# Key squares read from SBUF, output weights issued ahead of a state store, block-ones head sums, and output tiles begun inside the last norm

## The diff under test

- The block matrix `headm` (two 64x64 blocks of ones on the diagonal) is loaded as a constant; sums over a head's 64 features use it in one full-size product in place of two 64x64 ones.
- ScalarE's copy of the keys out of PSUM now carries the semaphore that frees the bank, and the square is taken from the copy in SBUF.
- `load(0)`, the first half of the output weights, is issued ahead of the state store of the pair before the last.
- In the pair loop `chunk_products(m + 1, 1)` stands ahead of `head_sums(m + 1, 1)`.
- In the last pair the first late modulation product `ada(0)` stands ahead of the second norm sum; behind that sum stand seven of eight steps of output tiles 4 and 5, in other PSUM banks, and their eighth step after the last piece of tiles 0 to 3. The later products, turns and ScalarE pieces are reordered.

```diff
@@ -125,6 +125,7 @@
         lv1 = cutA(C)
         lvm = cutA(NLEV * C).rearrange("p (l t) -> p l t", l=NLEV)
         id64 = cutA(C)
+        headm = cutA(P)
         scanm = cutA(N)
         omka, nw0, na0 = cutA(KT), cutA(KT), cutA(KT)
         lhid = cutA(N)
@@ -440,6 +441,11 @@
             order = [m for m, _ in MIXED]
             return 4 * (len(order) * (k // 4) + order.index(mu)) + k % 4 + 1
         PARTS = (slice(0, 3 * P), slice(3 * P, N))
+        ahead = {SPL: 3, SPL + 1: 1}
+
+        def first_bank(w):
+
+            return bk[:, ahead[w], 0:T // 2] if w in ahead else pj[:, w // 2 % 2, w % 2, 0:T // 2]
 
         def used(n):
 
@@ -501,8 +507,6 @@
                 sp.wait_ge(s_ada_mm, 1 + m)
                 pair_weights(m)
             for m in range(PAIRS):
-                if m == PAIRS - 1:
-                    load(0)
                 sp.wait_ge(s_pjm, NUSE * m + U_V + 1)
                 ada_group(m)
                 if m == PAIRS - 1:
@@ -514,6 +518,8 @@
                     pair_weights(m + 2)
                 if m == PAIRS - 1:
                     load(1)
+                if m == PAIRS - 2:
+                    load(0)
                 store_state(sp, m)
 
             sp.wait_ge(s_yT, PAIRS)
@@ -572,7 +578,7 @@
                 act.wait_ge(s_x[i], 16)
                 mark(A(R2[:, 4 * i:4 * i + 4, :], R0[:, 4 * i:4 * i + 4, :], ACT.Square), s_sq)
             for name, dst in (("scanm", scanm), ("maskM", maskM), ("lowm", lowm), ("lv1", lv1), ("lvm", lvm),
-                              ("id64", id64)):
+                              ("id64", id64), ("headm", headm)):
                 act.dma_start(dst, d[name]).then_inc(s_mask, 16)
             act.dma_start(ptab[:, :], d["page_table"]).then_inc(s_pt, 16)
             act.dma_start(prow[:, :], d["prow"]).then_inc(s_pt, 16)
@@ -620,8 +626,8 @@
                     act.wait_ge(s_pjm, NUSE * m + U_K + 1)
                     if m == 0:
                         act.wait_ge(s_xm, 3 * KT)
-                    mark(A(two(kT), pjs[1], ACT.Identity))
-                    mark(A(two(sqk), pjs[1], ACT.Square, scale=vecs[:, V_KK, m:m + 1]), s_ra)
+                    then(A(two(kT), pjs[1], ACT.Identity), s_ra)
+                    mark(A(sqk, kT, ACT.Square, scale=vecs[:, V_KK, m:m + 1]))
                 if part == "v":
                     act.wait_ge(s_pjm, NUSE * m + U_V + 1)
                     mark(A(two(vT), pjs[0], ACT.Identity), s_ra)
@@ -787,7 +793,7 @@
             def first_part(i, t):
                 c = slice(HALVES[i].start, min(HALVES[i].stop, T))
                 w = (KT - SPL) * i + t
-                ps = pj[:, w // 2 % 2, w % 2, 0:c.stop - c.start]
+                ps = first_bank(w)
                 act.wait_ge(s_om, w + 1)
                 mark(A(SQ[:, t, c], ps, ACT.Square), s_nq)
                 mark(A(Y[:, t, c], ps, ACT.Identity), s_oa)
@@ -820,11 +826,11 @@
             for t in range(SPL):
                 first_tile(t)
             first_part(0, 4)
-            ada_tiles(0)
+            first_part(0, 5)
             act.wait_ge(s_dd, 1)
             then(A(rsd, bag[:, 1:2], ACT.Ln, bias=GN_EPS))
             mark(A(rsd, rsd, ACT.Exp, scale=-0.5), s_dr)
-            first_part(0, 5)
+            ada_tiles(0)
             act.wait_ge(s_dd, 2)
             for hp in range(2):
                 act.dma_start(ydt[0:HD, hp * HD:(hp + 1) * HD], yd[hp * HD:(hp + 1) * HD]).then_inc(s_ydm, 16)
@@ -1074,9 +1080,7 @@
                     pe.wait_ge(s_rd, 3 * m + 2)
                 x = sqk if which == 0 else tmb
                 for a in range(2):
-                    for h in range(2):
-                        r = slice(h * HD, (h + 1) * HD)
-                        last = mm(pj[r, which, a, 0:HALF], ones[r, 0:HD], x[r, a * HALF:(a + 1) * HALF], start=True, stop=True)
+                    last = mm(pj[:, which, a, 0:HALF], headm, x[:, a * HALF:(a + 1) * HALF], start=True, stop=True)
                 last.then_inc(s_pjm, 1 if m or which else 2)
 
             def turn_v(m):
@@ -1260,10 +1264,7 @@
                 else:
                     pe.wait_ge(s_gna, 2 * m + 1)
                 x = ysq if n else yc
-                for h in range(2):
-                    r = slice(h * HD, (h + 1) * HD)
-                    last = mm(bk[r, 2, :], ones[r, 0:HD], x[r, :], start=True, stop=True)
-                last.then_inc(s_gnp, 1)
+                mm(bk[:, 2, :], headm, x, start=True, stop=True).then_inc(s_gnp, 1)
 
             def turn_state(m):
                 pe.wait_ge(s_Se, (NCH - 1) * (m + 1))
@@ -1297,7 +1298,7 @@
                               ident[:, :])
                 last.then_inc(s_dt, 1)
 
-            pe.wait_ge(s_mask, 96)
+            pe.wait_ge(s_mask, 112)
             for half in range(2):
                 lora_hidden(half)
                 for e in (0, 1):
@@ -1378,8 +1379,8 @@
                 outputs(m, NCH - 2)
                 outputs(m, NCH - 1)
                 if more:
+                    chunk_products(m + 1, 1)
                     head_sums(m + 1, 1)
-                    chunk_products(m + 1, 1)
                 turn_state(m)
                 ada_turn(m)
                 if more:
@@ -1387,19 +1388,19 @@
                 norm_sums(m, 0)
                 if m + 2 < PAIRS:
                     project(m + 2, 0, 0, 2)
-                norm_sums(m, 1)
                 if more:
+                    norm_sums(m, 1)
                     turn_bk(m + 1)
                 if m + 2 < PAIRS:
                     project(m + 2, 0, 2, 4)
 
 
-            pe.wait_ge(s_yT, PAIRS)
-            pe.wait_ge(s_Soa, PAIRS)
-            pe.wait_ge(s_pp, 3 * PAIRS)
             def ada(i):
                 pe.wait_ge(s_ada[i], 32)
-                pe.wait_ge(s_lr, i)
+                if i:
+                    pe.wait_ge(s_lr, i)
+                else:
+                    pe.wait_ge(s_ada_out, ADA_FIRST + PAIRS)
                 w = latew.rearrange("p (k e) -> p k e", k=KT)
                 ada_half(bk[:, 0, :], w, 0)
                 ada_half(bk[:, 0, :], w, 1).then_inc(s_wu, 1)
@@ -1446,16 +1447,21 @@
                 pe.wait_ge(s_nq, NQ_O1 + KT * (i + 1))
                 mm(out, ones[:, :], SQB[:, KT - 1, c], start=False, stop=True).then_inc(s_ns, 1)
 
-            def first_part(i, t):
+            def first_part(i, t, k0=0, k1=KT):
 
                 c = slice(HALVES[i].start, min(HALVES[i].stop, T))
                 w = (KT - SPL) * i + t
                 wt = out_weights(0, 1)[:, :, (t % 4) * P:(t % 4 + 1) * P]
-                pe.wait_ge(s_oa, w - 3)
-                for k in range(KT):
-                    last = mm(pj[:, w // 2 % 2, w % 2, 0:T // 2], wt[:, k, :], R1[:, k, c],
-                              start=(k == 0), stop=(k == KT - 1))
-                last.then_inc(s_om, 1)
+                if w in ahead:
+                    if k0 == 0:
+                        pe.wait_ge(s_Soa, PAIRS)
+                        pe.wait_ge(s_adr, ADA_FIRST + PAIRS)
+                else:
+                    pe.wait_ge(s_oa, w - 3)
+                for k in range(k0, k1):
+                    last = mm(first_bank(w), wt[:, k, :], R1[:, k, c], start=(k == 0), stop=(k == KT - 1))
+                if k1 == KT:
+                    last.then_inc(s_om, 1)
 
             def output_sums(i):
 
@@ -1517,15 +1523,20 @@
                 last.then_inc(s_bm, 1)
 
             ada(0)
+            norm_sums(PAIRS - 1, 1)
+            for t in (4, 5):
+                first_part(0, t, 0, KT - 1)
             early_part(28, 32)
-            first_part(0, 4)
+            for t in (4, 5):
+                first_part(0, t, KT - 1, KT)
+            first_part(0, 6)
+            pe.wait_ge(s_oa, SPL + 2)
             ada_turn(0)
-            for t in range(5, KT):
-                first_part(0, t)
+            first_part(0, 7)
+            ada(1)
+            output_sums(0)
             pe.wait_ge(s_ydm, 32)
             tr(bk[:, 3, 0:HD], ydt[0:HD, :], ident[0:HD, 0:HD]).then_inc(s_ydt, 1)
-            ada(1)
-            output_sums(0)
             first_part(1, 4)
             ada_turn(1)
             pe.wait_ge(s_r1, 1)
@@ -1819,7 +1830,7 @@
                 then(last, s_pp)
                 pool.wait_ge(s_pd, 5 * m + 3)
                 if m == 0:
-                    pool.wait_ge(s_mask, 96)
+                    pool.wait_ge(s_mask, 112)
                 else:
                     pool.wait_ge(s_sc, (NCH - 1) * m)
                 then(G.tensor_tensor(GT, id64.unsqueeze(1).to_broadcast([P, NCH, C]),
@@ -1968,7 +1979,7 @@
                     then(V.tensor_tensor(two(gT[v]), pjs[1] if m else bk[:, 0:2, 0:HALF], two(gT[v]), ALU.mult), s_rd)
                 if part == "cum":
                     dve.wait_ge(s_pa, 4 * m + 1)
-                    dve.wait_ge(s_mask, 96)
+                    dve.wait_ge(s_mask, 112)
                     then(V.tensor_tensor_scan(cum, scanm, sg, 0.0, ALU.mult, ALU.add))
```

(1 more changed line is left out.)

## The computation

```python
kk = heads(k * k_k)
kk = kk / jnp.maximum(jnp.sqrt(jnp.sum(kk * kk, axis=-1, keepdims=True)), 1e-12)
...
S_fin, ys = lax.scan(step, S0.astype(f32), seqs)
y = jnp.moveaxis(ys, 0, 1)
mean = jnp.mean(y, axis=-1, keepdims=True)
var = jnp.mean(jnp.square(y - mean), axis=-1, keepdims=True)
y = ((y - mean) * lax.rsqrt(var + GN_EPS)).reshape(B, T, D) * gn_w.astype(f32) + gn_b.astype(f32)
bonus = jnp.sum(r_h * k_h * r_k.astype(f32), axis=-1, keepdims=True) * v_h
y = (y + bonus.reshape(B, T, D)) * jax.nn.silu(g.astype(f32))
return y.astype(h.dtype) @ w_out, S_fin.astype(S0.dtype), h[:, -1]
```

## Baseline

| what | value |
| --- | --- |
| median of 3 runs | 1039.27 us (1038.73 to 1039.34) |
| the profiled execution's own time | 1040.29 us |
| its span in the profile | 1038.5 us |
| TensorE (PE) busy | 980.1 us, 94% of the span |
| VectorE (DVE) busy | 521.9 us, 50% |
| ScalarE (ACT) busy | 354.7 us, 34% |
| share of the chain that ended last | PE 87%, DVE 5%, DMA 3%, ACT 3% |
| mean granted TensorE clock | 0.976 |

### Profiler output for the unedited kernel

The page is one execution under the profiler, slowest core; times in us unless marked ns, Lnnn a source line. Parts: engine busy times, 40 slices in busy tenths (PEclk is TensorE's granted clock), DMA queues, the critical chain, the costliest instruction groups (busy, mean ns, idle before and its releaser), DMA issues.

```text
span 1038.5 us, 23997 instructions
## 1 busy us (share of the span) xinstructions
PE 980.1 (94%) x10509; PEld 704.2 (68%) x10509; DVE 521.9 (50%) x1008; ACT 354.7 (34%) x733; POOL 88.4 (9%) x146
## 2 busy tenths in 40 slices
PE   3889999999999999999999799999999999999996
PEld 1467767777676777767655478887775777776566
DVE  3985455554655556455565634566203555543106
ACT  2222423324242332334221334423323454444102
POOL 0011010110100111010010110000010001000101
PEclk9698999999999999999999899999999999999989
DMA  8602031220403112040082644016432224433002
GB/s 352 279 2 82 2 119 50 81 88 3 167 2 102 68 62 107 2 167 2 21 316 83 264 188 162 1 41 234 178 124 61 82 104 146 160 113 153 1 1 83
DMA packets 20136, 110.33 MB, mean 106 GB/s; under 512 B 7224, under 2 KB 11968, under 8 KB 13888
## 3 DMA queue, kind: packets, MB, share of 16 engines
q1 hardware_dynamic: 14144, 85.18, 21.9%
q0 software_dynamic: 2304, 20.97, 5.5%
q10 hardware_dynamic: 3584, 2.65, 0.8%
HBM read 102.27 MB, written 5.19 MB: 103 GB/s over the span
## 4 chain that ended last, share of the span: by engine, by line
PE 87%; DVE 5%; DMA 3%; ACT 3%; issue 1%; SPq 1%; ACTq 0%; DVEq 0%
PE pj L1049 22%; PE pj L1515 7%; PE pj L1436 6%; PE pj L1287 3%; PE pj L1609 3%; PE pj L1674 3%; PE bk L978 2%; PE bk L1661 2%; DMA XM<-in_ada 2%; PE pj L1456 2%; PE bk L1170 2%; PE bk L1160 2%; PE bk L1645 2%; PE pj L1693 2%; PE bk L1586 2%; PE bk L1646 2%
## 5 line engine op out<-in xcount | busy, mean ns | idle before, releaser
L1049 PE MATMUL pj<-XM,ring 128*128 128x260 f32 x992 | 256.3, 399 | 2.7 <-DVE R L1976 2.0
L1049 PEld LDWEIGHTS pj<-XM,ring 128*128 128x128 f32 x992 | 178.7, 191 | 41.8 <-issue 11.0
L1515 PE MATMUL pj<-R,ring 128*128 128x256 f32 (+1 forms) x352 | 78.3, 384 | 0.0
L1515 PEld LDWEIGHTS pj<-R,ring 128*128 128x128 f32 x352 | 66.6, 190 | 10.9 <-issue 0.9
L680 ACT ACTIVATE arena<-ring 64x256 f32<-64x256 f32 x80 | 33.2, 415 | 79.1 <-DVE ring L2030 77.8
L2038 DVE TENSOR_TENSOR arena<-arena,bk 128x512 f32<-128x512 f32 x40 | 27.5, 688 | 63.3 <-PE bk L1170 63.3
L2009 DVE TENSOR_TENSOR ring<-bk,arena 128x512 f32<-128x512 f32 x32 | 22.0, 689 | 36.8 <-PE bk L1115 36.2
L919 ACT ACTIVATE arena<-bk,arena 128x128 f32<-128x128 f32 (+3 forms) x32 | 16.9, 528 | 51.2 <-DVE arena L2324 51.2
L2033 DVE TENSOR_TENSOR arena<-bk,arena 128x512 f32<-128x512 f32 x40 | 27.4, 685 | 13.8 <-PE bk L1160 13.8
L1287 PE MATMUL pj<-R,ring 128*128 128x512 f32 x64 | 33.0, 628 | 1.4 <-DMA ring<-in_w_out 1.4
L1436 PE MATMUL pj<-XM,R 128*128 128x384 f32 (+1 forms) x128 | 33.8, 425 | 0.0
(11 more groups left out here) (372 smaller groups left out, 1805.6 us busy)
## 6 DMA issues: line engine op xcount, KB each, us to landing
ring<-in_ada SPq DMA_DIRECT2D x10, 2048.0 KB, 8.3
ring<-in_w_in SPq DMA_DIRECT2D x8, 2048.0 KB, 7.3
XM<-in_ada SPq DMA_DIRECT2D x6, 2048.0 KB, 13.5
ring<-in_b_w_in SPq DMA_DIRECT2D x3, 2048.0 KB, 7.8
ring<-in_w_out SPq DMA_DIRECT2D x2, 2048.0 KB, 8.0
R<-in_xT SPq DMA_DIRECT2D x2, 1040.0 KB, 6.0
R<-in_xT SPq DMA_DIRECT2D x1, 2080.0 KB, 12.5
XM<-in_Sd SPq DMA_DIRECT2D x1, 2048.0 KB, 18.0
```

The lines of the kernel that those rows point to most:

```text
L1049: last = mm(out, w[:, e, k, :], XM[:, e, k, a * HALF:(a + 1) * HALF], start=(k == 0), stop=(k == KT - 1))
L1515: last = mm(pj[:, v // 2 % 2, v % 2, 0:c.stop - c.start], w[:, k, e * P:(e + 1) * P], H1[:, k, c], start=(k == 0), stop=(k == KT - 1))
```

## Expected

The prediction took TensorE to bound the kernel where the change acts. Its terms, 4.5 + 1.4 + 2 - 0.5 = 7.4 us saved, gave 1031.9 us, range 1025.0 to 1036.0.

## On the chip

Change in run time: -0.58%.

| | before | after |
| --- | --- | --- |
| median | 1039.34 us (7 runs, 1038.73 to 1041.13) | 1033.31 us (7 runs, 1032.1 to 1036.66) |
| ratio of the times | 1 | 0.9942, 95% interval 0.9932 to 0.9951 |
| span of the profiled execution | 1038.5 us | 1031.5 us |
| TensorE busy | 980.1 us | 972.4 us |
| mean granted TensorE clock | 0.976 | 0.982 |

The kernel became 0.58% faster, 6.0 us; 1031.9 us was forecast, with a range of 1025.0 to 1036.0.

What follows compares the result with a forecast made beforehand.

Steps and rivals of the forecast that it cites:

- the square of the keys taken from SBUF: First-layer pair loop: LoRA products wait 6.0 us in eight places for ScalarE's square; 4.5 us of it counted as gain.
- The output tiles begun inside the last norm: Last norm: TensorE comes about 7 us forward, a new weight wait of some 7 us returns it; net 0.5 us lost.
- the block ones: Sums over a head's features: some 0.1 us saved on each of 31 sums, cut to 2 us as ends overlap.
- The wait of 1.4 us for the output weights: First output weights: the 1.4 us wait goes, since their load no longer stands behind a state store.
- The chunk products ahead of the head sums: Pair loop: swapping the head sums with the chunk products only changes order; no gain counted.

## Review

### Why the prediction was right, and which terms were off

The main cause of the gain is the square of the keys taken from SBUF. Before, the bank that the LoRA product writes was free only when ScalarE had both copied and squared the keys, and TensorE stood 0.65 us in each pair (1.37 in the first). With the square read from PSUM again, and nothing else altered, the changed kernel took 1039.14 us, and its ratio to the kernel before went from 0.9942 to 0.9986, 4.6 of the 6.0 us (2.5 to 6.8 from end to end of the two intervals). The forecast counted 4.5 us for this. Its reason held: a pair's period went from 59.78 to 60.37 us, so nearly all of the wait comes through, because the exponential that needs the LoRA product moved up with it. That the sizes agree so closely is luck, for the forecast had neither of two things that nearly cancel. In the first pair, with the longer wait, the 32 projection products that follow took 8.97 us at a mean granted clock of 0.81, against 7.28 at 1.00 with the shorter one: 1.7 us that no row of waits shows. And the last pair of the changed kernel lost time to gaps that are told below.

The output tiles begun inside the last norm brought nothing, as forecast. The forecast said that they would carry TensorE some 7 us forward into a new wait of some 7 us for the second late modulation group, and that the product behind it would run slow. Both are there: TensorE waited 6.9 us for the load, and the product took 3.18 us instead of 1.83. With the end of the last pair put back as it was the kernel took 1032.27 us, and the stretch from the last pair's first norm sum to the first tile of the second half of the tokens 33.29 us, against 33.39 in the changed kernel. That the load's place in the queue is the cause is shown by the kernel that issues it ahead of the loads of the second half: the wait vanished, the stretch took 26.21 us, and the kernel 1025.12 us. Between 574 and 591 us the DMA engines move 330 to 474 GB/s in the changed kernel, 408 on the mean, so a load that stands behind some 5 MB must wait its turn. The Trainium skill says in "DMA: Bandwidth & Descriptors", section "Queues, rings and completion order", that descriptors are consumed in ring order on each engine. The trace agrees: the load issued last, at 579.42, landed 13.6 us later, a load of 32 KB issued just ahead of it took 11.3 us, and issued first the same 2 MB landed in 8.0 us, before TensorE asked for them.

The mis-sized term is the block ones, one full-size product in place of two of 64x64 in the sums over a head's features. The forecast put 2 us on 31 such sums, from the comparison of one group of four small products (1.10 us) with one of two full ones (0.86 us). The two rows are not alike: the 1.10 us are a group that stands alone, the 0.86 us the first of three groups in close succession, of which the others took 0.96. With the small ones put back the kernel took 1035.03 us, 1.4 us more with overlapping intervals; a pair's period without a gap was 0.07 us longer, about 0.5 us in seven pairs; and the last pair's two norm sums took 2.03 us with either kind. One reason why the loop gains so little is in the trace: the norm sums there finish sooner, but the next instruction in TensorE's order, the turn of the keys, needs two VectorE products that don't come sooner, and now waits 0.40 us for them in six pairs that had no such wait before or with the small ones.

The wait of 1.4 us for the output weights went, as forecast, but the pair in which it stood did not get shorter by it. From the last LoRA product to the last turn of the state the kernel before took 88.19 us (482.14 to 570.33) and the changed one 89.21 (473.83 to 563.04). There TensorE stood 1.5 us with 30 of 32 small products of one group done, and 0.7 us in another group, both released by nothing in the profile. From start to end these two groups took 2.48 and 2.83 us; groups of their kind without a gap take 0.62 and 1.86, so the gaps cost 2.8 us, and without them this pair would have taken some 86.4 us. The kernel before shows no such gap in its last pair, but 1.2 us of them between 112 and 500 us, where the changed kernel has none. With the small ones put back and the load still early this pair has no gap, and takes 86.46 us (475.38 to 561.84), 1.73 less than before: the 1.4 us are gained where the gaps don't take them back. Whether the early load has to do with the gaps is open; undoing it alone was not tried.

So the sum came out near (6.0 us against 7.4) with the largest term right in its main part, the norm's near zero right, the block ones too high, and the 1.4 us of the output weights hidden in the changed kernel by gaps in the same pair. The two profiles add up as follows. At the last LoRA product the changed kernel is 8.3 us ahead: 0.3 at the first LoRA product, 2.1 in the first pair, 4.6 in six periods, and 1.3 by gaps that only the kernel before has there. In the last pair it loses 1.0, and across the norm nothing. The gaps were in no forecast and cost the changed kernel some 1.5 us on balance (2.8 less 1.3), the block ones fell short by as much, and the clock in the first pair gave 1.7: that the sum came so near is in part luck.

Two parts of the change were not undone alone. The chunk products ahead of the head sums were put down as worth nothing; of the 0.76 us that a period lost, 0.59 go with the square and 0.07 with the block ones, and the 0.10 that are left may be theirs. The load of the block constant was in no sum: TensorE waited 1.6 us for it near the start of the changed kernel's profile, 2.8 with the square from PSUM, and in the other three not at all.

### What to carry to other kernels

When two readers of a PSUM bank stand ahead of the next product into it, let one copy free the bank and feed the second reader from the copy: here it was worth nearly the whole wait, because the reader that moved fell into time in which its engine stood idle. Look at the granted clock of the work behind a wait too: the products behind the longer wait of the first pair took 1.7 us more. Before filling a gap on the bounding engine, look up what the work pulled forward will meet next: if that is a load whose issue hangs on the end of the same gap, the filling is worth nothing until the load moves too. A faster instruction pays only if what stands behind it in the same engine's order is ready sooner as well.

### What the runs showed of the hardware

The granted TensorE clock falls in the wait and stays low for the work behind it. In the changed kernel, around the second late modulation product, by stretches (us, TensorE busy and instructions, granted clock, DMA share, GB/s):

```profile
585.00:593.00 8.00, 1.15 (x6) 0.74 0.90 345
593.00:596.20 3.20, 3.12 (x17) 0.58 0.00 0
596.20:600.00 3.80, 3.80 (x21) 1.00 0.01 4
```

and with its load issued first:

```profile
585.00:587.00 2.00, 2.00 (x18) 1.00 0.69 203
```

After the 6.9 us of idle time the modulation product ran at a mean of 0.58, mostly the 1.2 GHz level, and took 3.18 us; then the clock was at 2.4 GHz again. With the load ahead there was no idle time, the clock was 1.00 and the product took 1.90 us. The late load thus cost its wait and some 1.3 us more. The Trainium skill names these two levels in "TensorE: Matmul & The Clock Gate", section "Part 1: The HAM clock gate"; the trace agrees, with 0.50 from 590 to 591 us and 1.00 from 596.2 us on.

The clock goes with a much shorter wait too. In the first pair of the kernel before, and of the one with the square from PSUM, TensorE waited 1.37 us for the LoRA product's bank and, after some 6 us of work, 2.0 to 2.1 us for VectorE; the 32 products behind ran at a mean of 0.81. In the four kernels with the square from SBUF the first of the two waits was 0.8 us, and the same products ran at 1.00. That is one profile of each kernel, and nothing else was varied to single out the wait.

The "issue" gaps were not expected. In the last pair they add up to 2.2 us in the changed kernel, to 0.8 with the square from PSUM, to 1.7 with the old end of the pair, and to 2.0 with the late load first. The kernel before and the one with the small ones have none there, but 1.2 and 1.5 us between 112 and 500 us. The kernel with the square from PSUM gives TensorE the same instructions in the same order as the changed one, and lacks its gap of 1.5 us, so the instructions alone don't place them. Of the eleven gaps between 112 and 560 us in the six profiles, eight (0.5 to 1.0 us) begin while a 16 KB packet of the queue that the profile calls "instruction" moves, or at most 0.8 us after its end; such packets come some 9 us apart. The three in the last pair's group with 30 of 32 products done (1.0 to 1.5 us) have none near them. Nothing that was run here shows what they are.
